# The first two weight units of a streaming encoder layer computed together, pair by pair, with one sum of squares

### What does this kernel compute?

```python
def trunk_layer(x, ...):
    z = rmsnorm(x, g_mix) @ w_in            # D_MODEL 1024 -> 3*512 + 2*512 columns
    q, k, v, u = split(z)
    o_attn = band_attention(q, k, v)        # 8 heads x 64
    a, g = split(u)
    u = a * sigmoid(g)
    o_conv = silu(layernorm(depthwise_conv31(u)))
    x = x + concatenate([o_attn, o_conv]) @ w_out
    h = rmsnorm(x, g_ffn)
    return x + (silu(h @ w_gate) * (h @ w_up)) @ w_down
# rmsnorm(x, g) = x * rsqrt(mean(x * x) + 1e-6) * g ; all inputs float32
```

### Which lines change?

The first two units are laid out a second time in HBM, as four pairs of 128-feature tiles with both units' columns side by side, and are loaded, split and multiplied pair by pair into two PSUM banks; both are done together. The squares of x move from VectorE to ScalarE, behind the splits; VectorE adds the eight squared tiles to one, and one matmul, after the fourth unit, takes the place of six in three places. The matmuls that turn the roots follow the fifth unit in place of the third. The high parts of the fourth and fifth unit (3 and 4) go ahead of the roots on ScalarE, their low parts ahead of the first scaled gate on VectorE, and `split_low(0, 1)` ahead of `gated(0)`. Three matmuls that only filled time are gone. Four taps of the convolution move from before the first run of queries and keys to later places, and up to 7 in place of 6 are done at each pair of heads.

```diff
@@ -67,6 +67,9 @@
 W_DOWN = W_GU + 2 * FF
 UNITS = W_DOWN + len(DOWN) * KD
 SLOTS = 5
+FIRST = 2
+PAIRS = KD // 2
+FW = FIRST * 2 * P
 
 
 G_MIX, G_FFN, G_FIN = 0, 8, 16
...
@@ -99,8 +102,8 @@
 V_TAPS += [(c, t) for t in range(2, TAPS - GROUPS) for c in range(FT)]
 GROUP_AT = {12 + 4 * g: g for g in range(GROUPS)}
 DVE_TAPS = len(V_TAPS)
-TAPS_U, TAPS_RUN = 5, 58
-RUN_TAPS, PAIR_TAPS = 3, 6
+TAPS_U, TAPS_RUN = 5, 54
+RUN_TAPS, PAIR_TAPS = 3, 7
 X_BANK, X_COL = 4, P
 LOG_EXP, SIGMOID, SILU = "natural_log_exp_and_others", "sigmoid_and_others", "silu_and_others"
 EXP_TANH = "exp_and_others"
...
@@ -359,6 +363,10 @@
 
         block = ctx.enter_context(nc.Block())
 
+        def first(w, i):
+
+            return w[:, 0:FIRST, :].rearrange("p s d -> p (s d)")[:, i * FW:(i + 1) * FW]
+
         def xo(k):
 
             return xu[:, k, PAST:PAST + W]
...
@@ -417,13 +425,11 @@
                 sp.dma_start(k_out[n * P:(n + 1) * P, :], kT[:, n % 2, C_OWN:C_OWN + W]).then_inc(k_sent[n % 2], 16)
 
             sp.dma_start(gains_xu[:, 0:GAINS + 2 * NU], x_first).then_inc(xu_in[0], 16)
-            sp.dma_start(w_raw[:, 0, 0:D // 2], w_units[0, :, 0:D // 2]).then_inc(w0_landed, 16)
-            sp.dma_start(xu[:, 2:4, :], x_u[0]).then_inc(xu_in[1], 16)
-            sp.dma_start(xu[:, 4:6, :], x_u[1]).then_inc(xu_in[2], 16)
-            sp.dma_start(w_raw[:, 0, D // 2:D], w_units[0, :, D // 2:D]).then_inc(w_landed[0], 16)
-            sp.dma_start(xu[:, 6:8, :], x_u[2]).then_inc(xu_in[3], 16)
-            loads(1, 3)
-            load(3)
+            for i in range(PAIRS):
+                if i:
+                    sp.dma_start(xu[:, 2 * i:2 * i + 2, :], x_u[i - 1]).then_inc(xu_in[i], 16)
+                sp.dma_start(first(w_raw, i), w_first[:, i, :, :].rearrange("p s d -> p (s d)")).then_inc(first_in[i], 16)
+            loads(FIRST, 4)
             sp.dma_start(cst[:, :], consts).then_inc(consts_in, 16)
 
             def load_halo(i):
...
@@ -600,42 +606,26 @@
 
 
             pe.wait_ge(setup, 3)
-            def sums(i):
-                for k in (2 * i, 2 * i + 1):
-                    last = pe.matmul(bank(7)[:, 0:NU], ones_d[:, :], x_sq[:, k, :], start=k == 0, stop=k == 5)
-                return last
-
-            pe.wait_ge(x_squared, 1)
-            sums(0)
-            for i in range(3):
-                pe.matmul(bank(6)[:, 0:P], ones_d[:, :], ident[:, :], start=True, stop=True)
-
-            def first_unit():
-
-                out = bank(0)[:, 0:NU]
-
-                for k in range(KD):
-                    if k == 0:
-                        pe.wait_ge(w0_hi, 1)
-                    elif k == KD // 2:
-                        hi_wait(0)
-                    pe.wait_ge(au_hi, k + 1)
-                    pe.wait_ge(au_lo, k + 1)
-                    wh = w_hi[:, 0, k * P:(k + 1) * P]
-                    pe.matmul(out, wh, a_hi[:, k, C_U:NT], start=k == 0, stop=False)
-                    pe.matmul(out, wh, a_lo[:, k, C_U:NT], start=False, stop=False)
-                    if k == 1:
-                        pe.wait_ge(w0_lo, 1)
-                    elif k == 5:
-                        lo_wait(0)
-                    if k % 2:
-                        for m in (k - 1, k):
-                            last = pe.matmul(out, w_lo[:, 0, m * P:(m + 1) * P], a_hi[:, m, C_U:NT], start=False,
-                                             stop=m == KD - 1)
-                    if k == 1:
-                        pe.wait_ge(x_squared, 2)
-                        sums(1)
-                last.then_inc(unit_done, 1)
+            def first_units():
+
+                for i in range(PAIRS):
+                    pe.wait_ge(first_hi, i + 1)
+                    for k in (2 * i, 2 * i + 1):
+                        pe.wait_ge(au_hi, k + 1)
+                        pe.wait_ge(au_lo, k + 1)
+                        for a in (a_hi, a_lo):
+                            for c in range(FIRST):
+                                at = (2 * c + k % 2) * P
+                                pe.matmul(bank(c)[:, 0:NU], first(w_hi, i)[:, at:at + P], a[:, k, C_U:NT],
+                                          start=k == 0 and a is a_hi, stop=False)
+                    pe.wait_ge(first_lo, i + 1)
+                    for c in range(FIRST):
+                        for k in (2 * i, 2 * i + 1):
+                            at = (2 * c + k % 2) * P
+                            last = pe.matmul(bank(c)[:, 0:NU], first(w_lo, i)[:, at:at + P], a_hi[:, k, C_U:NT],
+                                             start=False, stop=k == KD - 1)
+                        if i == PAIRS - 1:
+                            last.then_inc(unit_done, 1)
 
             def turn_roots():
 
...
@@ -646,8 +636,8 @@
                                      start=True, stop=True)
                 last.then_inc(turned_root, 1)
 
-            first_unit()
-            for j in range(1, 2 * FT):
+            first_units()
+            for j in range(FIRST, 2 * FT):
                 if j == 6:
                     pe.wait_ge(rcol_ready, 1)
                 elif j == 7:
...
@@ -655,10 +645,10 @@
                     pe.wait_ge(rstd_ready, 1)
                 project(W_U + j, bank(j)[:, 0:NU], lambda k: a_hi[:, k, C_U:NT], lambda k: a_lo[:, k, C_U:NT],
                         range(KD)).then_inc(unit_done, 1)
-                if j == 1:
+                if j == 3:
                     pe.wait_ge(sq_added, 1)
-                    sums(2).then_inc(summed, 1)
-                elif j == 2:
+                    pe.matmul(bank(7)[:, 0:NU], ones_d[:, :], x_sq[:, 0, :], start=True, stop=True).then_inc(summed, 1)
+                elif j == 4:
                     turn_roots()
 
 
...
@@ -1004,25 +994,26 @@
             roots = [0]
 
             act.preload_act_table_set(LOG_EXP)
-            split_high(0, 0)
-            split_high(1, 0)
-            act.wait_ge(w0_landed, 16)
-            act.activation(w_hi[:, 0, 0:D // 2], w_raw[:, 0, 0:D // 2], ACT.Copy).then_inc(w0_hi, 1)
-            split_high(2, 0)
-            split_high(3, 0)
-            split_high(4, 0)
-            split_high(5, 0)
-            act.wait_ge(w_landed[0], 16)
-            act.activation(w_hi[:, 0, D // 2:D], w_raw[:, 0, D // 2:D], ACT.Copy).then_inc(hi_done, 1)
-            split_high(6, 0)
-            split_high(7, 0)
-            highs(1, 3)
+            def square(i):
+                act.activation(x_sq[:, 2 * i:2 * i + 2, :], xu[:, 2 * i:2 * i + 2, :], ACT.Square).then_inc(x_squared, 1)
+
+            for i in range(PAIRS):
+                split_high(2 * i, 0)
+                split_high(2 * i + 1, 0)
+                act.wait_ge(first_in[i], 16)
+                act.activation(first(w_hi, i), first(w_raw, i), ACT.Copy).then_inc(first_hi, 1)
+            highs(FIRST, 3)
+            square(0)
+            square(1)
+            highs(3, 4)
+            square(2)
+            square(3)
+            highs(4, 5)
             act.wait_ge(summed, 1)
             act.activation(rstd[:, C_U:NT], bank(7)[:, 0:NU], ACT.Ln, bias=RMS_EPS).then_inc(rstd_log, 1)
             act.wait_ge(rstd_log, 1)
             act.activation(rstd[:, C_U:NT], rstd[:, C_U:NT], ACT.Exp, scale=-0.5).then_inc(rstd_ready, 1)
             act.preload_act_table_set(SIGMOID)
-            highs(3, 4)
 
             def gate(c):
 
...
@@ -1040,7 +1031,6 @@
                 act.activation(v[:, i, :], bank(i)[:, :], ACT.Copy, scale=rcol[:, i:i + 1]).then_inc(v_ready, 1)
 
             gate(0)
-            highs(4, 5)
             split_high(0, 1)
             split_high(1, 1)
             act.wait_ge(turned_root, 1)
...
@@ -1371,41 +1361,30 @@
                         dve.wait_ge(prod_added, g + 1)
                     tap(n)
 
-            def square(i):
-                tiles = xu[:, 2 * i:2 * i + 2, :]
-                dve.wait_ge(xu_in[i], 16)
-                dve.tensor_tensor(x_sq[:, 2 * i:2 * i + 2, :], tiles, tiles, ALU.mult).then_inc(x_squared, 1)
-
-            def low_half(c0, c1):
-
-                return dve.tensor_tensor(w_lo[:, 0, c0:c1], w_raw[:, 0, c0:c1], w_hi[:, 0, c0:c1].bitcast(F32),
-                                         ALU.subtract)
-
-            square(0)
-            split_low(0, 0)
-            split_low(1, 0)
-            dve.wait_ge(w0_hi, 1)
-            low_half(0, D // 2).then_inc(w0_lo, 1)
-            square(1)
-            for k in range(2, 6):
-                split_low(k, 0)
-            dve.wait_ge(hi_done, 1)
-            low_half(D // 2, D).then_inc(lo_done["dve"], 1)
-            split_low(6, 0)
-            split_low(7, 0)
-            square(2)
-            lows(1, 2)
-            square(3)
+            def add_squares(a, b):
+                return dve.tensor_tensor(x_sq[:, a, :], x_sq[:, a, :], x_sq[:, b, :], ALU.add)
+
+            for i in range(PAIRS):
+                split_low(2 * i, 0)
+                split_low(2 * i + 1, 0)
+                dve.wait_ge(first_hi, i + 1)
```

(31 more changed lines are left out.)

### Where does the old version spend its time?

The page is one execution under the profiler, slowest core; times in us unless marked ns, Lnnn a source line. Parts: engine busy times, 40 slices in busy tenths (PEclk is TensorE's granted clock), DMA queues, the critical chain, the costliest instruction groups (busy, mean ns, idle before and its releaser), DMA issues.

```text
span 381.4 us, 7211 instructions; the slowest of 8 cores (380.4 to 381.4 us)
## 1 busy us (share of the span) xinstructions
PE 371.0 (97%) x2910; PEld 352.0 (92%) x2910; DVE 244.9 (64%) x458; ACT 217.4 (57%) x376; POOL 104.1 (27%) x75
## 2 busy tenths in 40 slices
PE   7999999999999999999999999999999999999992
PEld 6899877899989898999999999999999999999991
DVE  3869999997985687746859953453553554254533
ACT  3586499674565785464664554554554464445431
POOL 1001111122013010000036545344434435343520
PEclk9999999999999999999999999999999999999997
DMA  7998796965979989856475667655555556666603
GB/s 182 324 301 229 210 208 140 260 121 125 242 170 243 204 205 290 180 139 183 155 211 177 189 186 249 188 196 178 176 193 185 167 188 197 205 195 210 200 21 112
DMA packets 22744, 73.73 MB, mean 193 GB/s; under 512 B 2452, under 2 KB 3220, under 8 KB 22584
## 3 DMA queue, kind: packets, MB, share of 16 engines
q1 hardware_dynamic: 18392, 58.06, 50.8%
q0 software_dynamic: 4032, 14.68, 17.2%
q10 hardware_dynamic: 288, 0.53, 0.4%
HBM read 71.07 MB, written 2.45 MB: 193 GB/s over the span
## 4 chain that ended last, share of the span: by engine, by line
PE 92%; ACT 2%; DMA 2%; DVE 1%; POOL 1%; issue 0%; SPq 0%; DVEq 0%
PE s_psum L585 10%; PE s_psum L577 10%; PE s_psum L578 10%; PE a_psum L577 8%; PE a_psum L578 8%; PE a_psum L585 7%; PE c_psum L577 6%; PE c_psum L578 6%; PE c_psum L585 6%; PE c_psum L791 2%; PE s_psum L749 2%; PE s_psum L774 2%; PE s_psum L691 2%; PE s_psum L692 2%; PE s_psum L693 2%; DMA gains_xu<-x_u 2%
## 5 line engine op out<-in xcount | busy, mean ns | idle before, releaser
L499 POOL TENSOR_TENSOR w_lo<-w_raw,w_hi 128x1024 fp32r<-128x1024 f32 x32 | 79.8, 2493 | 123.9 <-ACT w_hi L967 123.9
L967 ACT ACTIVATE w_hi<-w_raw 128x1024 fp32r<-128x1024 f32 x81 | 85.5, 1057 | 35.0 <-DMA w_raw<-w_units 34.9
L1300 DVE TENSOR_TENSOR w_lo<-w_raw,w_hi 128x1024 fp32r<-128x1024 f32 x49 | 62.8, 1281 | 36.0 <-ACT w_hi L967 35.9
L577 PE MATMUL s_psum<-f_hi,w_hi 128*128 128x260 f32 x160 | 39.3, 283 | 0.0
L578 PE MATMUL s_psum<-f_lo,w_hi 128*128 128x260 f32 x160 | 39.3, 283 | 0.0
L518 POOL DMA_DIRECT2D w_lo<-w_units x14 | 13.1, 934 | 88.1 <-ACT w_lo L972 73.2
L1347 DVE SCALAR_TENSOR_TENSOR y<-u,cst,y 128x256 f32<-128x256 f32 x72 | 30.2, 479 | 0.5
L578 PEld LDWEIGHTS s_psum<-f_lo,w_hi 128*128 128x128 f32 x160 | 30.2, 189 | 0.0
L577 PEld LDWEIGHTS s_psum<-f_hi,w_hi 128*128 128x128 f32 x160 | 30.1, 188 | 0.0
L577 PE MATMUL a_psum<-a_hi,w_hi 128*128 128x256 f32 (+3 forms) x104 | 27.9, 300 | 0.0
L578 PE MATMUL a_psum<-a_lo,w_hi 128*128 128x256 f32 (+3 forms) x104 | 26.8, 290 | 0.0
(11 more groups left out here) (286 smaller groups left out, 998.2 us busy)
## 6 DMA issues: line engine op xcount, KB each, us to landing
w_raw<-w_units SPq DMA_DIRECT2D x81, 512.0 KB, 4.2
w_hi<-w_units POOLq DMA_DIRECT2D x14, 512.0 KB, 8.4
w_lo<-w_units POOLq DMA_DIRECT2D x14, 512.0 KB, 7.1
comb<-band_bias SPq DMA_DIRECT2D x16, 320.0 KB, 7.1
xh<-x_h SPq DMA_DIRECT2D x4, 482.0 KB, 8.1
xt_halo<-x_t SPq DMA_DIRECT2D x1, 1536.0 KB, 10.2
cache<-cache_kT SPq DMA_DIRECT2D x1, 1024.0 KB, 7.7
cache<-cache_v SPq DMA_DIRECT2D x1, 1024.0 KB, 13.0
```

Of the source, the lines that this page charges most:

```text
L499: pool.tensor_tensor(w_lo[:, n % SLOTS, :], w_raw[:, n % SLOTS, :], w_hi[:, n % SLOTS, :].bitcast(F32), ALU.subtract).then_inc(lo_done["po ...
L577: pe.matmul(out, wh, hi(k), start=start and k == kts[0], stop=False)
L967: act.activation(w_hi[:, n % SLOTS, :], w_raw[:, n % SLOTS, :], ACT.Copy).then_inc(hi_done, 1)
L1300: dve.tensor_tensor(w_lo[:, n % SLOTS, :], w_raw[:, n % SLOTS, :], w_hi[:, n % SLOTS, :].bitcast(F32), ALU.subtract).then_inc(lo_done["dve ...
```

### How long did it take before?

| | before |
|---|---|
| time, median of 3 runs | 383.48 us (383.05 to 383.74) |
| the profiled execution, its own time | 383.16 us |
| span of the core shown | 381.4 us |
| granted TensorE clock, mean of the 8 cores | 0.994 to 0.997 |
| TensorE matmuls busy | 371.0 us (97%) |
| VectorE busy | 244.9 us (64%) |
| VectorE busy from 28 to 40 us | 11.80 of 12 us |
| ScalarE busy | 217.4 us (57%) |
| GpSimd busy | 104.1 us (27%) |
| busy share of the DMA engines, 8 to 28 us | 0.98 to 1.02 in each stretch of 4 us |

### What was predicted before the run?

TensorE was taken to bound the kernel, short first of data, then of VectorE where the change acts; 383.5 us plus 1.1 us for V's later start gave 384.6 us, range 382.8 to 386.0.

### Did it help?

Run time went up by 0.99%.

| | before | after |
|---|---|---|
| time | 383.48 us | 387.5 us (387.45 and 387.50) |
| ratio | | 1.0099, 95% interval 1.0063 to 1.0135 |
| span of the slowest core, profiled execution | 381.4 us | 385.7 us |
| that execution's own time | 383.16 us | 387.50 us |
| start of the logarithm of the root, eight cores | 18.04 to 19.17 us | 24.41 to 26.47 us |

In three of the five executions of the kernel after, a pair of cores of one die ran at a lower clock and the time was 402.5 to 404.2 us; they are left out. By the ratio, which is taken between the means (387.48 us of two executions, 383.68 of five), the kernel became 3.8 us slower, 1%; the two times of the first row are 4.0 us apart.

The account below looks back on a forecast made before the run.

Parts of the forecast that it names:

- the late root: Sum of squares behind unit 3: root ready at 24.8 us, not 20.06; V starts 1.1 us later.
- The gain at the start: On TensorE in the first units: with pairs, unit 2 starts at about 16.0 us, 2.7 us earlier.
- the distance from the root to V: On VectorE: root ready at 24.8 us, gated(0) at about 28.0, then 14.3 us of work until 42.3.
- the wait of 1.3 us for unit 5: TensorE waits some 1.3 us for unit 5's high part behind the turned roots; its own chain still reaches V at 40.3.
- V's start before: On TensorE in the kernel before: 22.49 + 0.7 + five units of 3.6 put V's start at 41.2 us.
- the four taps: Four convolution taps on VectorE that move later match its later start; no size given.

### Why was the prediction right in direction and wrong in size?

The forecast was 384.6 us, 1.1 us more than before, between 382.8 and 386.0, and it was measured at 387.5, 3.8 us more. Slower was right, and the mechanism that was named, the late root that makes VectorE the last to be ready for V, is the one that acts. Two terms failed. The gain at the start was put at 2.7 us, with unit 2 at 16.0 us; it was 1.3, with unit 2 at 17.4. And TensorE's clock was taken as full throughout, at no cost, while it fell to half in the first pairs and again behind the waits. On the slowest cores the sum becomes: 1.1 forecast, 1.3 more because the root is ready at 26.07 and not at 24.8, 0.3 because V of before starts at 40.86 and not at 41.2, and 1.5 for half clock in V; that is 4.2 of the 4.3 us between the spans.

- **The main cause, stated outright.** The sum of squares now stands behind the fourth unit, so the root comes 6 us later, and V starts 2.7 us later on the slowest core. Gate, halo splits and low parts of weights stand behind it in the lists of ScalarE and VectorE, and TensorE waits for two weights: 1.25 us for the high part of unit 5, and 0.7 to 1.8 us for the low part of unit 8, with which V begins. With the late root alone, and what the change orders around it, put into the kernel before, it took 388.3 us against 383.1. With the sum left late and those weights made ahead, the changed kernel took 384.0 against 383.0.
- **Right: the distance from the root to V.** The forecast had the root ready at 24.8 us and V at 42.3, 17.5 us apart, from VectorE's list (16.1 us without a pause, less 1.8, and the table load ahead). On the slowest core the root was ready at 26.07 (25.60 + 0.47) and V started at 43.58, 17.5 us apart. It holds because the engines go through their lists in order. The Trainium skill says so on the page "PSUM — Partial Sum Buffer", section "Engine vs sequencer instructions": "ScalarE/VectorE/GpSimdE queues are strict FIFO." The trace agrees: the high part of unit 5, which needs no root, starts at 29.43, 0.05 us behind the start of the last copy of the roots, 4.3 us behind the logarithm; put ahead of those copies in the list it started 2.6 us behind it.
- **Right: the wait of 1.3 us for unit 5**, measured at 1.25 on all eight cores. It was put down as harmless, since V was thought to wait longer anyway. In the changed kernel that holds, as V starts at the same distance from the root with or without half clock behind the wait. But with the low part of unit 8 alone made ahead the kernel still took 386.7 us: the wait and, on five of eight cores, the half clock behind it then decide.
- **Mis-sized: the gain at the start.** Unit 2 was to start as soon as its own high part was split, at 16.0 us, 2.7 earlier. It started at 17.4 on the slowest core, 1.3 earlier. Its high part was ready only at 16.9 there (15.82 + 1.06), as its data landed later (the split starts at 15.7 on the median core, before at 14.9). And even that did not decide: TensorE does not wait for it on any core, but was still at the pairs, which it had begun at 8.45 us and done in part at half clock.
- **Missed: the clock.** The change takes away three fillers and the two sums that TensorE did in its waits for data. The prediction took every duration at full clock. On six of eight cores the granted clock fell to half for a time between 8 and 16 us, on the slowest behind 1.95 us without work. That is the smaller part: with nine filling matmuls that held it at 1.00 on all cores up to 16 us the time was 386.9 us. After the wait of 1.8 us before V, which four cores had, it fell on two. V took 39.6 us in place of 38.1 there, 1.5 us of the 4.3 by which the spans of the slowest cores differ. Without that fall the time would hardly be shorter, though: another core with full clock in V, but a later root, had a span of 385.6 us against 385.7.
- **Mis-sized: V's start before**, reckoned as 41.2 us from units of 3.6 and read as 40.86; 0.3 us that made the change look better than it is.
- **Missed: the spread between cores.** The start of V lies within 1.1 us over the cores before and within 2.1 after, and the time is the slowest core's. With the weights made ahead of the root, V started 1.4 us earlier than before on the median core, and the kernel was still not faster.
- **Right as far as rows show: the four taps cost nothing.** From the first matmul of queries and keys to the end of the span it is 302.5 us on the slowest core of either kernel (381.4 - 78.9, 385.7 - 83.2). No run moved them alone.

The half clock is one of two levels, 0.50 and 1.00 of the granted clock. On the slowest core the eight high matmuls of the second pair took 2.1 us (11.22 to 13.30) and those of the fourth 1.2 (15.64 to 16.82):

```profile
11.22 0.90 PE L619 MATMUL s_psum<-a_hi,w_hi 128*128 128x318 f32 x2 [0.18 <-ACT w_hi L1004]
...
13.30 0.75 PE L625 MATMUL s_psum<-a_hi,w_lo 128*128 128x318 f32 x4
...
15.64 0.45 PE L619 MATMUL s_psum<-a_hi,w_hi 128*128 128x318 f32 x2
...
16.82 0.74 PE L625 MATMUL s_psum<-a_hi,w_lo 128*128 128x318 f32 x4
```

and the stretch of that core from 9.8 to 13 us:

```profile
9.80:13.00 3.20, 3.02 (x12) 2.62 (x12) 2.77 (x6) 3.20 (x7) 0.00 (x0) 0.50 1.04 358
```

The Trainium skill, page "TensorE: Matmul & The Clock Gate", section "Part 1: The HAM clock gate (the "warmup" mystery)", gives the levels as 1.2 and 2.4 GHz; by the granted clock of 0.50 and 1.00 and by these two durations the trace agrees.

What stays open is which part of the later landing of unit 2 comes from the packed layout and which from the run: with the first two units by pairs, but the sums and the root as before, the last pair was late too (a wait of up to 2.3 us), but its layout was not tried with the old order of loads. On the median core the high part of unit 2 was begun at 14.6 and 14.9 us in the two kernels with the old order, and at 14.8 to 16.5 in the six with pairs, so a difference between executions alone is not a likely reason.

### What carries over to other kernels?

When a small result that many later steps need (here a root) is moved to save work on the busiest engine, follow the lists of the engines that use it to the next thing the busiest engine waits for; here three sums of 1.24 us became one of 0.69, while V came 18.45 us behind the root's logarithm where 14.7 was possible with the weights ahead. What does not need that result, above all the next weights, should stand ahead of what does in every in-order list. Price an idle gap of TensorE at more than its length: see whether the granted clock falls behind it, and whether fillers that the change removes were what kept it up.

### What did the runs show of the hardware?

- The wait of 1.25 us of TensorE for unit 5 was followed by half clock on four of eight cores of the changed kernel, on five with the parts of unit 8 made ahead, on six in the kernel before with the late root and on seven with nine fillers at the start, and by full clock on the others, in the same execution of the same program. It costs such a core 1.1 us: V started 17.5 us behind the logarithm in place of 16.5.
- The wait of 1.8 us before V was followed by half clock on four of the seven cores that had it in these kernels (V took 39.6 to 39.8 us in place of 38.0 to 38.1); one of 0.7 us never was, on the 17 cores that had it.
- The cost of a wait is thus not additive: a core that falls to half clock in unit 5 comes later to V, waits less there and keeps full clock in V, and starts V at the same distance behind its logarithm, within 0.02 us, as one that does not.
